# A hybrid decoder step: router and one-hots in column strips, cache pages in whole transfers on two queues, exponentials in place

## The chip, the cores and the metric

The kernel runs on one core of a Trainium2 chip. The metric is the device time of one execution in microseconds (us), the median over several runs; lower is better. The engines are TensorE (PE, with its weight loads PEld), VectorE (DVE), ScalarE (ACT), GpSimd (POOL) and SyncE (SP), which only issues DMAs. ACT and POOL issue DMAs too.

## What is computed

Two layers of a decoder for a prompt of 1024 rows and 8 sample rows, D = 1024, all float32. Cut to what the change touches:

```python
# even layer, sample rows: the cache lies in pages of 128 rows, 8 pages for each of 8 samples
kidx_all = concat([gather_pages(kidx_pool, page_table), ki])        # 64 columns a row
rel   = relu(einsum('bthd,bsd->bths', qi, kidx_all))                # indexer; then top-k of the keys
logits = einsum('bthgd,btnhd->bthgn', q, k_sel) * HEAD_DIM**-0.5 + bias
p = softmax(logits);  o = einsum('bthgn,btnhd->bthgd', p, v_sel)    # a kv row has 128 + 128 columns
# odd layer, sample rows: three branches on three caches
kc, vc = nsa_compress_kv(concat([gather_pages(cmp_pool, page_table), kvc]), ...)
# selected blocks of gather_pages(slc_pool, page_table); the last 512 rows of win_buf
# prompt rows: the same two attentions, in blocks of 128 queries
# after each mixer: mixture of 16 experts, the two best of the best group of four
s = sigmoid(x @ w_router)                                           # (1032, 16)
slot_tok = zeros(n_blocks * 128).at[dest].set(tok)                  # tokens sorted by expert, in blocks of 128
y_slots = map(expert_block, (block_e, slot_tok))                    # only blocks that hold tokens need work
y = segment_sum(y_slots[dest] * wts, tok)
```

## The kernel before

The program is a chain of stages. Each has one block in which every engine runs its own instruction list, with semaphores between them; at its end semaphores are cleared and all engines meet at a barrier. So nothing of a stage starts before the last engine has ended the one ahead, and a stage costs what its slowest engine or queue takes. The order on each engine is the order in which the code is written.

The places that the change touches:

- `stage_project` (L687, even layer) multiplies the 1032 modulated rows by a weight in column chunks. SP stores the results `z_cols` (L711) and loads later chunks `w_cols` (L684).
- `stage_modulate` (L458), where it is followed by a router: for each tile of 128 rows PE transposes eight 128x128 pieces (L597), ACT copies them to `featT_ffn` (L529), and PE multiplies the tile before by the router's weight (L1883), 16 columns wide; a float32 matmul leaves two records in the trace.
- `stage_route` (L1923) turns the scores into block numbers. SP issues nine transfers of 2 MB there, the first experts' weights (L1916). DVE makes one-hots, PE sums them (L2024). In layer 0, ACT also fills the 15 blocks of `y_slots` that may get no work with zeros (L1986), and waits for them.
- `sample_logits` (L1397) runs for the caches named a, slc and win. For each sample `b`, SP reads a page number and issues transfers of the page (`page_loads`, L1644 to L1651): keys `s_K`, values `s_V`, and for a the indexer keys `s_Ki`, so three a page for a and two for slc; win has four keys and four values a sample. K and Ki are double buffered: SP waits for the transposes of `b - 2`. PE transposes the keys (L1503, L1511), ACT and DVE copy, PE multiplies (L1519, L1527). A loop (`turns`, L129) holds the samples.
- `stage_compress` (L3235): for each sample SP loads 8 pages of 128 x 256 into one of two buffers (L3292), PE transposes 16 pieces (L3322), DVE and ACT copy.
- `AttendUnits` (L899), the prompt attention of both layers. Unit `n`: PE's logits (L932), DVE's masked logits and maximum (`largest`, L953 to L958) into `lg[n % 2]`, ACT's exponentials (L969 to L975) into `prob[n % 2]`, PE's transposes of `prob` (L941).

Of the kernel before, what the change touches and what calls it, by code (L numbers as in the profile page):

```python
# [457 lines left out]
def stage_modulate(nc, G, layer, gain_dram, first, rows_dram=None, following=None, router=None):  # L458
# [3 lines left out]
    with ExitStack() as c:  # L462
# [19 lines left out]
        with nc.Block() as block:  # L482
# [21 lines left out]
            @block.gpsimd  # L504
            def _(pool):
                pool.memset(ss[:, :, :], 1.0).then_inc(ss_filled, 1)
                if router is not None:
                    router.gpsimd(pool)

            @block.scalar  # L510
            def _(act):
# [26 lines left out]
                for t in range(1, NM):  # L538
                    copy_tile(t)
                if router is not None:  # L540
                    router.scores(act)
# [48 lines left out]
            def _(pe):  # L590
                for t in range(NM):
# [11 lines left out]
                if router is not None:  # L603
                    pe.wait_ge(copied, NM)
                    router.logits(pe, featT, TILES, NB)
# [81 lines left out]
def stage_project(nc, G, W, prompt_rows, sample_rows):  # L687
# [4 lines left out]
    with ExitStack() as c:  # L692
# [4 lines left out]
        z_summed, copied_dve, copied_act, s_copied, stored0, stored1 = sems = \  # L697
            signals(nc, c, "z_summed z_copied_dve z_copied_act z_s_copied z_stored0 z_stored1")
# [200 lines left out]
class AttendUnits:  # L899
# [3 lines left out]
    def __init__(self, nc, c):  # L903
# [5 lines left out]
        self.prob = [tile_of(nc, c, f"prob{i}", [P, 1024]) for i in range(2)]  # L909
# [26 lines left out]
    def turn(self, pe, n, blocks, ident):  # L936
# [3 lines left out]
        for j in range(blocks):  # L940
            last = pe.transpose(self.t_ps[:, j, :], self.prob[n % 2][:, j * P:(j + 1) * P], ident[:, :])  # L941
# [455 lines left out]
def sample_logits(nc, G, st, name, load_keys, n_tiles, branch, V, kidx=None):  # L1397
# [11 lines left out]
    with ExitStack() as c:  # L1409
        K = [tile_of(nc, c, f"s_K{i}", [P, n_tiles, P]) for i in range(TURN)]  # L1410
        Ki = [tile_of(nc, c, f"s_Ki{i}", [P, n_tiles, HD]) for i in range(TURN)]
# [10 lines left out]
        sems = signals(nc, c, "keys_loaded0 keys_loaded1 kidx_loaded0 kidx_loaded1 staged k_transposed kT_copied "  # L1422
                              "ki_transposed kiT_copied l_summed l_copied r_summed r_copied l_stored sp_passed pe_passed")
        keys_loaded, kidx_loaded = sems[0:2], sems[2:4]
        (staged, k_transposed, kT_copied, ki_transposed, kiT_copied, l_summed, l_copied, r_summed, r_copied,
         l_stored, sp_passed, pe_passed) = sems[4:]
        spans = [(a, min(a + 512, past)) for a in range(0, past, 512)]

        with nc.Block() as block:

            @block.sync
            def _(sp):
                def one(i, s):
                    b = i * TURN + s
                    if has(i, s, TURN, TURN):

                        sp.wait_ge(k_transposed, b - 1)
                        sp.sem_inc(sp_passed, 1)
                        if kidx:
                            sp.wait_ge(ki_transposed, b - 1)  # L1440
                            sp.sem_inc(sp_passed, 1)
                    load_keys(sp, b, K[s], V, Ki[s], keys_loaded[s], kidx_loaded[s])

                turns(sp, NB, TURN, one)
                sp.wait_ge(l_stored, stores * NB)

            @block.vector
            def _(dve):
                def one(i, s):
# [3 lines left out]
                    if kidx and has(i, s, TURN, 1):  # L1453
# [11 lines left out]
                    if has(i, s, TURN, TURN):  # L1465
# [5 lines left out]
                turns(dve, NB, TURN, one)  # L1471

            @block.scalar
            def _(act):
                def one(i, s):
# [8 lines left out]
                    if has(i, s, TURN, 1):  # L1484
# [8 lines left out]
                turns(act, NB, TURN, one)  # L1493

            @block.tensor
            def _(pe):
                def one(i, s):
                    b = i * TURN + s
                    if has(i, s, TURN, 1):
                        pe.wait_ge(kT_copied, b)  # L1500
                    pe.wait_ge(keys_loaded[s], (i + 1) * (16 * 2 * n_tiles))
                    for j in range(n_tiles):
                        last = pe.transpose(t_ps[:, j, :], K[s][:, j, :], ident[:, :])  # L1503
                    last.then_inc(k_transposed, 1)
                    if kidx:
                        if has(i, s, TURN, 1):
                            pe.wait_ge(kiT_copied, b)
                        pe.wait_ge(kidx_loaded[s], (i + 1) * (16 * n_tiles))
                        pe.sem_inc(pe_passed, 1)
# [4 lines left out]
                    if has(i, s, TURN, 1):  # L1514
# [7 lines left out]
                    if kidx:  # L1522
                        pe.wait_ge(kiT_copied, b + 1)
                        pe.wait_ge(l_copied, (b + 1) * 2)
                        pe.sem_inc(pe_passed, 1)
# [5 lines left out]
                turns(pe, NB, TURN, one)  # L1531
        clear_signals(nc, sems)


def sample_attend(nc, G, st, n_tiles, branch, V, first_key, gate, accumulate):
# [6 lines left out]
    with ExitStack() as c:  # L1542
# [9 lines left out]
        with nc.Block() as block:  # L1552
# [31 lines left out]
            def _(pe):  # L1584
# [5 lines left out]
                for b in range(NB):  # L1590
                    cols = slice(b * NH, (b + 1) * NH)
                    for j in range(n_tiles):
                        pe.matmul(o_ps[:, cols], V[:, b * n_tiles + j, :], PT[:, j, cols], start=(j == 0), stop=False)
# [50 lines left out]
def page_loads(sp, G, b, cache, sources):  # L1644


    n_pool = cache.shape[0]
    for j in range(PAGES):
        page = sp.value_load(G["pages"][0:1, bass.ds(b * PAGES + j, 1)], min_val=0, max_val=n_pool - 1)
        for dst, cache_view, sem in sources:  # L1650
            sp.dma_start(dst(j), cache_view(page)).then_inc(sem, 16)  # L1651
# [2516 lines left out]
```

## Time and profile before

| | us |
|---|---|
| median of 3 runs (5351.43 to 5359.94) | 5355.51 |
| the profiled execution | 5340.56 |
| its span in the trace | 5338.8 |
| PE busy | 3763.1 (70%) |
| DVE busy | 1782.4 (33%) |
| ACT busy | 894.4 (17%) |
| POOL busy | 514.0 (10%) |

The profiled execution is 14.95 us, or 0.28%, below the median. All times of rows are from the start of its span. A row of a timeline gives the start, the duration, the engine (with q: its DMA queue), the line, the operation with output and input, the count, and in brackets the idle time of the engine before it with what ended it.

### The profile page before, as it was taken

The numbers are of one execution on the slowest core, as the hardware profiler recorded it, in microseconds if no ns is written. First come the engines' busy times: TensorE is split into PE (matmuls) and PEld (weight loads), VectorE is DVE, ScalarE is ACT, GpSimd is POOL, SyncE is SP. The second block draws the span as 40 slices with busy tenths as digits, with TensorE's granted clock in tenths as the row PEclk, the third lists the DMA queues.
The fourth block names the chain that finished last, engine by engine and source line by source line (L and its number), as shares of the span: only waits on it lengthen the run. The fifth ranks groups of instructions, "written<-read, shape, count | busy, mean of one in ns | idle before, by whom it ended". The sixth has DMA issues, their size and how long they took to land. (4 is left out here: it accounts for less than half of the span.)

```text
span 5338.8 us, 47576 instructions
## 1 busy us (share of the span) xinstructions
PE 3763.1 (70%) x15057; PEld 2281.0 (43%) x15058; DVE 1782.4 (33%) x3980; ACT 894.4 (17%) x1631; POOL 514.0 (10%) x668
## 2 busy tenths in 40 slices
PE   5699353563187699949979999144778446879994
PEld 1344232341045344424438888143566333544442
DVE  1200577662513111140016665414544211321113
ACT  0100222220001000020013332012444200100001
POOL 0000321210000000010011111002211000000001
PEclk8899566675576799969979988565788656879997
DMA  9421210002013796231220000131000112185563
GB/s 337 157 76 58 75 34 20 20 14 61 24 38 110 270 320 227 100 119 63 77 73 28 29 29 1 39 87 40 16 17 2 52 48 70 45 319 188 189 217 134
DMA packets 280313, 510.39 MB, mean 96 GB/s; under 512 B 40933, under 2 KB 134461, under 8 KB 279368
## 3 DMA queue, kind: packets, MB, share of 16 engines
q1 hardware_dynamic: 253372, 432.66, 23.7%
q0 software_dynamic: 11648, 42.08, 2.2%
q10 hardware_dynamic: 15100, 33.22, 1.6%
q8 instruction: 104, 1.70, 0.1%
q14 instruction: 89, 0.73, 0.0%
HBM read 431.26 MB, written 80.87 MB: 96 GB/s over the span
## 5 line engine op out<-in xcount | busy, mean ns | idle before, releaser
L740 PE MATMUL z_ps<-w_cols,featT 128*128 128x438 f32 (+1 forms) x1664 | 626.4, 536 | 3.5 <-PEq L113 3.5
L740 PEld LDWEIGHTS z_ps<-w_cols,featT 128*128 128x128 f32 x1664 | 315.1, 191 | 314.1 <-issue 314.1
L2235 PE MATMUL g_ps<-wg,xT 128*128 x736 | 327.0, 598 | 1.7 <-issue 0.9
L2252 PE MATMUL y_ps<-wd,hT 128*128 x736 | 326.8, 597 | 1.3
L2235 PE MATMUL u_ps<-wu,xT 128*128 x736 | 323.4, 592 | 0.0
L2292 DVE TENSOR_TENSOR hid<-sg,u_ps 128x512 f32<-128x512 f32 x46 | 31.6, 687 | 607.6 <-PE u_ps L2235 607.6
L765 DVE COPY z_cols<-z_ps 128x438 f32<-128x438 f32 (+1 forms) x52 | 32.1, 617 | 600.5 <-PE z_ps L740 501.4
L975 ACT ACTIVATE prob<-lg,nmax 128x128 f32<-128x128 f32 (+7 forms) x192 | 143.7, 748 | 478.8 <-DVE nmax L958 473.4
L824 PE MATMUL mix_ps<-w_out_cols,featT 128*128 128x512 f32 x512 | 222.2, 594 | 0.0
L2235 PEld LDWEIGHTS g_ps<-wg,xT 128*128 128x128 f32 x736 | 141.2, 192 | 179.4 <-issue 179.4
L2235 PEld LDWEIGHTS u_ps<-wu,xT 128*128 128x128 f32 x736 | 140.0, 190 | 175.9 <-issue 175.9
L2252 PEld LDWEIGHTS y_ps<-wd,hT 128*128 128x128 f32 x736 | 136.2, 190 | 164.8 <-issue 164.8
L958 DVE CUSTOM_DVE_ANT_0 lg<-lg_ps,biased 128x128 f32<-128x128 f32 (+7 forms) x192 | 139.1, 725 | 182.5 <-PE lg_ps L932 161.5
L941 PE MATMUL t_ps<-ident,prob 128*128 128x128 f32 x816 | 149.1, 316 | 45.7 <-ACT prob L975 24.8
L949 PE MATMUL o_ps<-V,probT 128*128 128x64 f32 x576 | 104.1, 345 | 106.9 <-DVE cat L1344 106.9
L1012 DVE TENSOR_SCALAR_CACHE_REDUCE top_flag<-top_signed,top_guess 128x384 f32<-128x384 f32 (+5 forms) x186 | 175.9, 946 | 6.2
L941 PEld LDWEIGHTS t_ps<-ident,prob 128*128 128x128 f32 x816 | 115.3, 165 | 106.5 <-ACT prob L975 62.2
L1503 PE MATMUL s_t_ps<-ident,s_K 128*128 128x128 f32 x160 | 40.0, 426 | 166.7 <-DMA s_V<-in_cache_a_kv 82.8
L597 PE MATMUL hT_ps<-ident,h_tile 128*128 128x128 f32 (+1 forms) x288 | 60.8, 382 | 133.0 <-DVE h_tile L565 128.8
L824 PEld LDWEIGHTS mix_ps<-w_out_cols,featT 128*128 128x128 f32 x512 | 97.0, 191 | 127.0 <-issue 125.3
L949 PEld LDWEIGHTS o_ps<-V,probT 128*128 128x128 f32 x576 | 98.0, 258 | 117.1 <-issue 116.3
L2300 DVE COPY y_rows<-y_ps 128x512 f32<-128x512 f32 x46 | 31.8, 692 | 310.6 <-PE y_ps L2252 310.6
(731 smaller groups left out, 5825.6 us busy)
## 6 DMA issues: line engine op xcount, KB each, us to landing
wg<-in_w_expert_gate SPq DMA_DIRECT2D x32, 2048.0 KB
wu<-in_w_expert_up SPq DMA_DIRECT2D x32, 2048.0 KB, 9.7
wd<-in_w_expert_down SPq DMA_DIRECT2D x32, 2048.0 KB, 9.8
w_ada<-in_w_ada SPq DMA_DIRECT2D x24, 2048.0 KB, 17.7
y_slots<-y_rows ACTq DMA_DIRECT2D x46, 512.0 KB, 8.0
cx<-z_even SPq DMA_DIRECT2D x24, 512.0 KB, 4.7
w_cols<-in_o_w_in SPq DMA_DIRECT2D x12, 886.0 KB, 6.8
z_odd<-z_cols SPq DMA_DIRECT2D x48, 221.5 KB
```

Source lines behind the costliest of these rows:

```text
L597: last = pe.transpose(hT_ps[t % RING][:, k, 0:rows], h[t % RING][0:rows, k * P:(k + 1) * P], G["ident"][0:rows, 0:rows])
L740: last = pe.matmul(acc[q % 4][:, 0:n], featT[:, k, m * P:(m + 1) * P], w[i % 2][:, k, 0:n], start=(k == 0), stop=(k == KC - 1))
L765: dve.tensor_copy(out[i % 2][:, m, 0:n], acc[q % 4][:, 0:n]).then_inc(copied_dve, 1)
L824: last = pe.matmul(acc[q % 4][:, :], featT[:, k, m * P:(m + 1) * P], w[half][:, k, :], start=(k == 0), stop=(k == KC - 1))
L941: last = pe.transpose(self.t_ps[:, j, :], self.prob[n % 2][:, j * P:(j + 1) * P], ident[:, :])
L949: last = pe.matmul(self.o_ps[:, :], self.probT[n % 2][:, j, :], v, start=(j == 0), stop=(j == len(values) - 1))
L958: dve.tensor_tensor_reduce(self.lg[n % 2][:, 0:width], self.lg_ps[n % 2][:, 0:width], self.biased[n % 2][:, P:P + width], -1.0, 3e38, ALU. ...
L975: act.activation(self.prob[n % 2][:, 0:width], self.lg[n % 2][:, 0:width], ACT.Exp, bias=self.nmax[:, n % 2:n % 2 + 1], scale=-1.0, accum_ ...
L1012: step(dve.tensor_scalar(self.flag[:, 0:n], self.sign[:, 0:n], now[:, :].bitcast(F32), 0.0, ALU.is_ge, ALU.add, accum_out=self.count[:, :] ...
L1503: last = pe.transpose(t_ps[:, j, :], K[s][:, j, :], ident[:, :])
L2235: last = pe.matmul(ps[:, :], xT[:, j, :], wt[:, ring, j, :].rearrange("p one f -> p (one f)"), start=(j == 0), stop=(j == KC - 1))
L2252: last = pe.matmul(y_ps[:, cols], hT[:, f, :], X.down[:, ring, f, cols] .rearrange("p one f -> p (one f)"), start=(f == 0), stop=(f == FC ...
```

## The change

- Fill: the zero fill of `y_slots` in layer 0's `stage_route` is gone. Instead SP issues, as the first two things in the even `stage_project`, two copies from `x_prompt` in DRAM to the same 15 blocks (7.86 MB), and waits for them at that stage's end. The rows only have to be finite.
- Router: the weight lies in 32 columns, 16 of them zero, and is what is held; the features move. Eight matmuls go to four strips of 32 output rows (`sum_parts`); ACT copies the strips (`copy_parts`); one more matmul with stacked identities sums them and turns them (`fold_parts`), a tile later.
- One-hots of `stage_route`: strips likewise, with a copy on DVE and one more matmul.
- Pages: keys and values come as one transfer of 128 x 256 into `s_KV`, which holds all 64 pages. For a, SP loads those and POOL the indexer pages; for slc and compress SP loads the even pages and POOL the odd ones; win has one transfer a sample. The loops over samples are written out.
- Prompt attention: `exponentials` writes over `lg[n % 2]`, `prob` is gone, and `largest(n)` waits for the transposes of unit `n - 2` instead of its exponentials.

```diff
+def finite_slots(sp, G, sem):
+    at, end, n = ALWAYS * P, BLOCKS * P, 0
+    while at < end:
+        rows = min(SEQ, end - at)
+        sp.dma_start(G["y_slots"][at:at + rows, :], G["x_prompt"][0, 0:rows, :]).then_inc(sem, 16)
+        at, n = at + rows, n + 16
+    return n
...
@@ stage_project, SP
+                filling = finite_slots(sp, G, slots_filled) if fill else 0
                 for i, (c0, n) in enumerate(chunks):
...
+                if fill:
+                    sp.wait_ge(slots_filled, filling)
@@ stage_modulate, ACT
                 for t in range(1, NM):
                     copy_tile(t)
+                    if router is not None and t >= 2:
+                        router.copy_parts(act, t - 2, P)
@@ stage_modulate, PE, after the transposes of tile t + 1
                         pe.wait_ge(copied, t)
-                        router.logits(pe, featT, t - 1, P)
+                        if t >= 2:
+                            router.fold_parts(pe, t - 2, P)
+                        router.sum_parts(pe, featT, t - 1, P)
@@ Router
-        for k in range(KC):
-            last = pe.matmul(self.l_ps[0:rows, t, :], featT[:, k, t * P:t * P + rows], self.w[:, k, :],
-                             start=(k == 0), stop=(k == KC - 1))
+        if t:
+            pe.wait_ge(self.part_copied, t)
+        for k in range(KC):
+            last = pe.matmul(self.part_ps[k % 4 * 32:(k % 4 + 1) * 32, 0:rows], self.w[:, k, :],
+                             featT[:, k, t * P:t * P + rows], start=(k < 4), stop=(k >= 4))
+    def copy_parts(self, act, t, rows):
+        act.wait_ge(self.parts_summed, t + 1)
+        if t:
+            act.wait_ge(self.summed, t)
+        act.copy(self.part[:, 0:rows], self.part_ps[:, 0:rows]).then_inc(self.part_copied, 1)
+    def fold_parts(self, pe, t, rows):
+        pe.wait_ge(self.part_copied, t + 1)
+        pe.matmul(self.l_ps[0:rows, t, :], self.part[:, 0:rows], self.fold[:, :], start=True, stop=True)\
+          .then_inc(self.summed, 1)
@@ stage_route, PE
-                    last = pe.matmul(slot_ps[:, :], part_hit[q // GROUP % 2][:, q % GROUP, :], row_hit[:, q, :],
-                                     start=(q == 0), stop=(q == PAIRS - 1))
+                    last = pe.matmul(strip_ps[q % 4 * 32:(q % 4 + 1) * 32, :], row_hit[:, q, :],
+                                     part_hit[q // GROUP % 2][:, q % GROUP, :], start=(q < 4), stop=(q >= PAIRS - 4))
+                pe.wait_ge(strip_copied, 1)
+                pe.matmul(slot_ps[:, :], strip[:, :], fold[:, :], start=True, stop=True).then_inc(slots_summed, 1)
@@ AttendUnits
         if n >= 2:
-            dve.wait_ge(self.exp_done, n - 1)
+            dve.wait_ge(self.p_transposed, n - 1)
...
-        if n >= 2:
-            act.wait_ge(self.p_transposed, n - 1)
...
-        act.activation(self.prob[n % 2][:, 0:width], self.lg[n % 2][:, 0:width], ACT.Exp, bias=self.nmax[:, n % 2:n % 2 + 1],
+        act.activation(self.lg[n % 2][:, 0:width], self.lg[n % 2][:, 0:width], ACT.Exp, bias=self.nmax[:, n % 2:n % 2 + 1],
@@ sample_logits
+                for b in range(NB):
+                    load_keys(sp, b, KV, keys_loaded[b])
                 sp.wait_ge(l_stored, stores * NB)
+            @block.gpsimd
+            def _(pool):
+                for b in range(NB):
+                    if more and b >= TURN:
+                        pool.wait_ge(ki_transposed if kidx else k_transposed, b - 1)
+                    load_more(pool, b, KV, Ki[b % TURN] if kidx else None, more_loaded[b % TURN])
@@ stage_compress, SP with first = 0 and POOL with first = 1
+                for j in range(first, PAGES, 2):
+                    at = (s - 1) * PAGES + j
+                    page = eng.value_load(G["pages"][0:1, at:at + 1], min_val=0, max_val=cache.shape[0] - 1)
+                    eng.dma_start(rows[s % CROWS][:, j, :], cache[page]).then_inc((rows_loaded, more_loaded)[first][s % CROWS], 16)
```

On SP at the start of `sample_logits` for cache a, before (a `TENSOR_LOAD` with the two `ISA` behind it reads a page number, the other `ISA` sets an address):

```order
L1649 TENSOR_LOAD pages
L1649 ISA x2
L1651 ISA
L1651 DMA s_K_6930<-in_cache_a_kv 128x128
L1651 ISA
L1651 DMA s_V<-in_cache_a_kv 128x128
L1651 ISA
L1651 DMA s_Ki_6932<-in_cache_a_kidx 128x64
```

and after, on SP:

```order
L1667 TENSOR_LOAD pages
L1667 ISA x2
L1668 ISA
L1668 DMA s_KV<-in_cache_a_kv 128x256
L1667 TENSOR_LOAD pages
```

and after, on POOL, which had nothing to do in this stage:

```order
L1668 DMA s_Ki_6870<-in_cache_a_kidx 128x64
L1667 TENSOR_LOAD pages
L1667 ISA x2
L1668 ISA
L1668 DMA s_Ki_6870<-in_cache_a_kidx 128x64
```

Three transfers behind one page number on SP became one on SP and, behind a page number of its own, one on POOL.

On PE in layer 0's modulate stage with the router, the first tiles, before (`hT_ps` is the bank of the transposes, `r_l_ps` that of the router's sums):

```order
L597 MATMUL hT_ps_9663<-ident,h_tile_9657 128x128 x8
L597 MATMUL hT_ps_9664<-ident,h_tile_9658 128x128 x8
L1883 MATMUL r_l_ps<-w_router_sb,featT_ffn 128x16 x8
L597 MATMUL hT_ps_9665<-ident,h_tile_9659 128x128 x8
L1883 MATMUL r_l_ps<-w_router_sb,featT_ffn 128x16 x8
```

and after:

```order
L601 MATMUL hT_ps_10010<-ident,h_tile_10004 128x128 x8
L1915 MATMUL r_part_ps<-featT_ffn,w_router_sb 32x128 x8
L601 MATMUL hT_ps_10011<-ident,h_tile_10005 128x128 x8
L1929 MATMUL r_l_ps<-r_fold,r_part_sum 128x16
L1915 MATMUL r_part_ps<-featT_ffn,w_router_sb 32x128 x8
```

with, on ACT, a copy of strips behind each copy of a tile:

```order
L529 COPY featT_ffn<-hT_ps_10009 128x8x128
L1923 COPY r_part_sum<-r_part_ps 128x128
L529 COPY featT_ffn<-hT_ps_10010 128x8x128
L1923 COPY r_part_sum<-r_part_ps 128x128
L529 COPY featT_ffn<-hT_ps_10011 128x8x8
```

A fold that waits for ACT now stands between the transposes of one tile and the router's sums.

On SP at the start of the even `stage_project`, after:

```order
L701 DMA y_slots<-in_x_prompt 64x16384
L701 DMA y_slots<-in_x_prompt 64x14336
L731 DMA z_even<-z_cols_1105 128x438 x8
L692 DMA w_cols_840<-in_e_w_in 128x4x438 x2
```

The two copies moved ahead of the first stores, which headed this list before.

## Rows read from the trace of the kernel before

**Rows 1.** The table by stretch: busy time and records per engine, granted clock, DMA.

```profile
core 0: us, PE busy (x) PEld busy (x) DVE busy (x) ACT busy (x) POOL busy (x), PEclk, DMA share, GB/s
219.00:522.00 303.00, 301.80 (x876) 148.60 (x876) 18.69 (x35) 15.70 (x30) 0.05 (x1) 0.99 0.17 60
1226.00:1385.00 159.00, 64.93 (x224) 31.39 (x224) 23.29 (x56) 16.60 (x24) 0.00 (x0) 0.64 0.26 69
4203.00:4208.00 5.00, 1.83 (x22) 1.56 (x22) 1.99 (x9) 0.00 (x0) 0.00 (x0) 0.50 0.49 210
4236.00:4360.00 124.00, 44.20 (x112) 17.81 (x112) 11.37 (x32) 8.10 (x8) 0.00 (x0) 0.58 0.25 70
```

**Rows 2.** The waits of PE: tile, line, awaited; us in total, times, longest.

```profile
PE s_t_ps L1503 <- DMA s_V<-in_cache_a_kv: 82.8, 8, 21.6
...
PE s_t_ps L1503 <- DMA s_V<-in_cache_d_slc: 70.7, 8, 19.4
...
PE cmp_t_ps L3322 <- DMA cmp_rows<-in_cache_d_cmp: 52.9, 8, 15.1
...
PE s_t_ps L1503 <- DMA s_V<-in_cache_d_win: 13.2, 6, 8.6
```

**Rows 3.** Timeline of layer 0's route stage, to PE's first expert work.

```profile
1709.68 0.33 SPq L1975 DMA_DIRECT2D b_router_sb<-in_b_router  x1
1710.59 58.77 ACTq L1986 DMA_DIRECT2D y_slots<-zero_rows  x15
1784.83 1.94 PE L2223 MATMUL xT_ps<-ident,xb 128*128 128x128 f32 x8 [46.29 <-PEq L113]
```

**Rows 4.** Timeline of layer 1's route stage, which has no fill.

```profile
4678.16 0.33 SPq L1975 DMA_DIRECT2D b_router_sb<-in_b_router  x1
4710.44 0.14 DVE L2135 TENSOR_SCALAR moe_plan<-r_end 1x1 int32<-1x1 f32 x1
4713.24 4.34 SPq L1916 DMA_DIRECT2D wd<-in_w_expert_down  x1
4719.28 1.94 PE L2223 MATMUL xT_ps<-ident,xb 128*128 128x128 f32 x8 [12.30 <-PEq L113]
```

**Rows 5.** Timeline of cache a's logits: SP's first pages, and PE for two samples.

```profile
1229.46 0.35 SPq L1651 DMA_DIRECT2D s_K<-in_cache_a_kv  x1
1231.61 0.34 SPq L1651 DMA_DIRECT2D s_K<-in_cache_a_kv  x1
1262.29 1.94 PE L1503 MATMUL s_t_ps<-ident,s_K 128*128 128x128 f32 x8 [6.61 <-DMA s_V<-in_cache_a_kv]
1281.38 1.97 PE L1503 MATMUL s_t_ps<-ident,s_K 128*128 128x128 f32 x8 [8.67 <-DMA s_V<-in_cache_a_kv]
```

**Rows 6.** Timeline of compress: SP's pages, and one sample's transposes.

```profile
3491.35 37.93 SPq L3292 DMA_DIRECT2D cmp_rows<-in_cache_d_cmp  x34
3510.62 3.68 PE L3322 MATMUL cmp_t_ps<-ident,cmp_rows 128*128 128x128 f32 x16 [5.53 <-DMA cmp_rows<-in_cache_d_cmp]
```

**Rows 7.** Timeline of POOL at the combine stage: two gathers of 128 rows.

```profile
5283.72 0.94 POOL L2336 DMA_INDIRECT m_y<-y_slots,moe_idx  x1 [62.93 <-PEq L2321]
5284.96 0.94 POOL L2336 DMA_INDIRECT m_y<-y_slots,moe_idx  x1 [0.30 <-issue]
```

**Rows 8.** The list of DMA issues: count, KB each, median us from issue to landing.

```profile
m_y<-y_slots,moe_idx POOLq DMA_INDIRECT x36, 5.6
...
s_V<-in_cache_a_kv SPq DMA_DIRECT2D x64, 64.0 KB, 1.8
```

**Rows 9.** Timeline of one tile of modulate with router; strips in project.

```profile
1697.68 3.43 PE L1883 MATMUL r_l_ps<-w_router_sb,featT_ffn 128*128 128x16 f32 x16
1697.93 1.01 ACT L529 COPY featT_ffn<-hT_ps 128x1024 f32<-128x1024 f32 x1 [4.00 <-PE hT_ps L597]
...
268.56 1.68 PE L643 MATMUL smp_part_ps<-w_cols,smp_T 128*32 128x438 f32 x16
```

**Rows 10.** Costliest groups of the page: the masked logits of prompt attention.

```profile
L958 DVE CUSTOM_DVE_ANT_0 lg<-lg_ps,biased 128x128 f32<-128x128 f32 (+7 forms) x192 | 139.1, 725 | 182.5 <-PE lg_ps L932 161.5
```

More of the change, by code:

```diff
@@ L507, in _ @@
                 if router is not None:
-                    router.gpsimd(pool)
+                    router.gpsimd(pool, G)
             @block.scalar
@@ L1450, in one @@
                     b = i * TURN + s
-                    if kidx and has(i, s, TURN, 1):
+                    if kidx and b:
                         dve.wait_ge(r_summed, b)
@@ L1469, in one @@
                     dve.tensor_copy(L[s][:, past:past + 1], new_ps[:, 0:1]).then_inc(l_copied, 1)
-                turns(dve, NB, TURN, one)
+                for b in range(NB):
+                    one(b // TURN, b % TURN)
             @block.scalar
@@ L1491, in one @@
                            .then_inc(l_stored, 16)
-                turns(act, NB, TURN, one)
+                for b in range(NB):
+                    one(b // TURN, b % TURN)
             @block.tensor
@@ L1498, in one @@
                     b = i * TURN + s
[L1499 removed]
+                    if b:
                         pe.wait_ge(kT_copied, b)
[L1501 removed]
+                    pe.wait_ge(keys_loaded[b], 16 * keys)
+                    if more and not kidx:
+                        pe.wait_ge(more_loaded[s], (i + 1) * (16 * more))
                     for j in range(n_tiles):
[L1503 removed]
+                        last = pe.transpose(t_ps[:, j, :], KV[:, b * n_tiles + j, 0:KVW], ident[:, :])
                     last.then_inc(k_transposed, 1)
                     if kidx:
[L1506 removed]
+                        if b:
                             pe.wait_ge(kiT_copied, b)
[L1508 to L1509 removed]
+                        pe.wait_ge(more_loaded[s], (i + 1) * (16 * more))
                         for j in range(n_tiles):
@@ L1529, in one, with sample_attend @@
                           .then_inc(r_summed, 1)
-                turns(pe, NB, TURN, one)
-        clear_signals(nc, sems)
-def sample_attend(nc, G, st, n_tiles, branch, V, first_key, gate, accumulate):
+                for b in range(NB):
+                    one(b // TURN, b % TURN)
+        clear_signals(nc, sems + keys_loaded, more_loaded if more else ())
+def sample_attend(nc, G, st, n_tiles, branch, KV, first_key, gate, accumulate):
     ident, row_bias = G["ident"], G["row_bias"]
@@ L1641, in sample_concat, with page_loads @@
         clear_signals(nc, sems)
[L1644 to L1651, printed above, removed]
+def page_loads(eng, G, b, pages, cache, dst, sem):
+    for j in pages:
+        at = b * PAGES + j
+        page = eng.value_load(G["pages"][0:1, at:at + 1], min_val=0, max_val=cache.shape[0] - 1)
+        eng.dma_start(dst(j), cache[page]).then_inc(sem, 16)
 def stage_even_sample(nc, G):
@@ L1860, in __init__, with stack_identities @@
         self.s = tile_of(nc, c, "moe_s", [P, NT, NEXP])
+def stack_identities(pool, step, G, sem, fold, n):
+    step(pool.tensor_copy(fold, G["ident"][:, 0:n]), sem)
+    for g in range(1, 4):
+        step(pool.tensor_tensor(fold, fold, G["ident"][:, g * 32:g * 32 + n], ALU.add), sem)
 class Router:
@@ L3263, in stage_compress, with load_pages @@
          v_T, v_copied, w_cleared, w_loaded) = sems[10:]
-        LOADS = [1] + [PAGES] * NB
-        def rows_count(s):
-            return 16 * sum(LOADS[s % CROWS:s + 1:CROWS])
+        LOADS = [1] + [PAGES // 2] * NB
+        MORE = [0] + [PAGES // 2] * NB
+        def load_pages(eng, first):
+            for s in range(1, CSEQ):
+                if s >= CROWS:
+                    for i in range(4):
+                        eng.wait_ge(bank_T[i], s - CROWS + 1)
+                for j in range(first, PAGES, 2):
+                    at = (s - 1) * PAGES + j
+                    page = eng.value_load(G["pages"][0:1, at:at + 1], min_val=0, max_val=cache.shape[0] - 1)
+                    eng.dma_start(rows[s % CROWS][:, j, :], cache[page]).then_inc((rows_loaded, more_loaded)[first][s % CROWS], 16)
         with nc.Block() as block:
@@ L3284, in _ @@
                           .then_inc(w_loaded, 16)
-                for s in range(1, CSEQ):
-                    if s >= CROWS:
-                        for i in range(4):
-                            sp.wait_ge(bank_T[i], s - CROWS + 1)
-                    for j in range(PAGES):
-                        page = sp.value_load(G["pages"][0:1, (s - 1) * PAGES + j:(s - 1) * PAGES + j + 1], min_val=0,
-                                             max_val=cache.shape[0] - 1)
-                        sp.dma_start(rows[s % CROWS][:, j, :], cache[page]).then_inc(rows_loaded[s % CROWS], 16)
+                load_pages(sp, 0)
             @block.gpsimd
```

164 lines of the change are left out of this document (77 added, 87 removed).

## The prediction

> **What bounds the kernel now.** I read the table by stretch first, for the stages that the diff touches, then the waits of PE, then timelines. PE is busy 70% of the span, but that is a mean over stages with other limits. The even projection is bound by PE: 301.80 of 303.00 us busy, the DMA engines 0.17 busy [rows 1]. The logits of cache a and of slc are not: PE works 64.93 of 159 us and 44.20 of 124 us, the DMA engines are about a quarter busy [rows 1], and what PE waits for is a page: 82.8 us in a, 70.7 in slc, 52.9 in compress, 13.2 in win [rows 2]. A page lands 1.8 us after its issue [rows 8], and SP's pages of cache a follow each other at 1231.61 - 1229.46 = 2.15 us [rows 5], 17.2 for eight. So PE waits for SP to issue, not for bytes. With barriers between stages, time saved on that queue is time of the kernel, until the next limit.
>
> The second place is between the route stage and the experts. In layer 0 from the stage's first issue to PE's first expert work it takes 1784.83 - 1709.68 = 75.15 us [rows 3], in layer 1 4719.28 - 4678.16 = 41.12 [rows 4]. Only layer 0 has the fill, whose issues alone hold ACT's queue for 58.77 us [rows 3].
>
> **The fill.** Removing it makes layer 0 like layer 1: 75.15 - 41.12 = 34.0 us off. It comes back as 7.86 MB beside the even projection. A DRAM to DRAM copy of 4.19 MB in the trace (the window cache, to its output) moves at 210 GB/s with a DMA share of 0.49 [rows 1], so the fill is about 37 us of such traffic under 303 us of PE work with a share of 0.17: I cost it at nothing. The cover is PE's work; SP's stores and chunk loads behind it on the queue are not due in the stage's first tens of us. Without cover it costs up to its 37 us, and nothing is gained.
>
> **One-hots of the route stage.** PE's sums get shorter, DVE gets a copy and a fold to wait for. In layer 1 DVE ends at 4710.44 + 0.14, but SP's ninth weight load is issued until 4713.24 + 4.34 = 4717.6, and PE starts 1.7 us later [rows 4]. DVE has 7 us to spare: nothing either way.
>
> **The router.** A tile takes ACT 4.00 + 1.01 = 5.01 us now, PE-bound: 3.43 of it are 16 router records of 0.214 [rows 9]. As strips, from the 16 records of 438 columns in 1.68 us [rows 9] at the full clock, 16 of 128 columns take 1.68 x 128 / 438 = 0.49, at half the clock 0.98. But PE and ACT now wait for each other in a ring: transposes 1.95 (the form is in [rows 5]), copy of the tile 1.01, copy of the strips, fold 2 x 0.214 = 0.43, strips 0.98. The strips' copy has an eighth of the elements: between 0.13 and 1.01 [rows 9], I take 0.3. Sum 4.67 against 5.01: 0.34 x 8 tiles, less the longer tail, 2 us a stage, 4 in both; bounds 8 gained to 8 lost.
>
> **Pages, the unknown price.** SP's single transfers have a price: 34 pages in 37.93 us, 1.12 each [rows 6]. POOL's direct transfers don't occur. Its nearest row is a gather of 128 rows: 0.94 us, the next 5284.96 - 5283.72 = 1.24 later [rows 7]. A page needs a read of its number as well; on SP that and the rest of the instructions are 1.12 - 0.35 = 0.77 [rows 5, 6]. So POOL's page costs p = 1.24 if the read hides, 1.24 + 0.77 = 2.01 if nothing does. I take 1.45, nearer the gather, which has an index fetch and descriptors for 128 rows in it already. Its landing takes between SP's 1.8 and the gather's 5.6 [rows 8]; I take 3.7.
>
> *Cache a.* PE's chain without waits is (159 - 82.8) / 8 = 9.5 us a sample; the seven later waits are (82.8 - 21.6) / 7 = 8.7 [rows 1, 2]. Period 18.3, and the two starts shown are 19.1 apart [rows 5]. After: PE 9.5, SP 8 x 1.12 = 9.0, POOL 8p = 11.6, which is then what is late. Seven periods save 7 x (18.3 - 11.6) = 46.7; the first page set 17.2 + 1.8 - 11.6 - 3.7 = 3.7. Sum 50. With p = 1.24 and 1.8: 66. With 2.01 and 5.6: 12.
>
> *slc.* Chain (124 - 70.7) / 8 = 6.7, waits (70.7 - 19.4) / 7 = 7.3, period 14.0 [rows 1, 2]. After: SP 4.5, POOL 4p = 5.8, PE 6.7 becomes the bound. 7 x 7.3 + (14.0 + 1.8 - 5.8 - 3.7) = 57; ends 60 and 44.
>
> *Compress.* Transposes 3.68 [rows 6], waits (52.9 - 15.1) / 7 = 5.4 [rows 2], period 9.1. With two buffers, a load of 4p + 3.7 and 3.68 of transposes alternate: (5.8 + 3.7 + 3.68) / 2 = 6.6. 7 x 2.5 plus 1.3 for the first set: 19; ends 31 and 0.
>
> *win.* One issue where eight stood: of 13.2 us [rows 2] I take 5, between 0 and 11.
>
> On this a page of the Trainium skill speaks against the change: "DMA: Bandwidth & Descriptors", section "Issuing engines are not separate DMA queues", says that issuing from several engines saves only the sequencers' time, usually small beside the transfers. Here the rows show the sequencer's time as the large part, 17.2 us of issues for landings of 1.8. If the page's usual case held, the pages would gain nothing (rival 3).
>
> **Exponentials in place.** `largest(n)` now waits for the transposes of `n - 2`. PE runs them ahead of the logits of `n`, for which `largest(n)` waits anyway: 161.5 of its 182.5 us of idle time end with those [rows 10]. Nothing. If that cover were gone, it would cost the transposes' length on some units.
>
> **Sum.** 34 + 4 + 50 + 57 + 19 + 5 = 169 against the profiled execution of 5340.56: 5171. That execution is 14.95 below the median of the runs, so on the median's scale 5355.5 - 169 = 5186.
>
> **Rivals.**
> 1. *POOL's page is dear* (p from 1.7 to 2.4). At 2.01 with landings of 5.6 the sum is 34 + 4 + 12 + 44 + 0 + 5 = 99, so 5256. For it: reading the number and issuing stand in one instruction list, and nothing in the rows shows them overlapping. Against: SP's own page, read and all, takes 1.12 [rows 6].
>    The same page of the skill, section "Anatomy of one DMA — SWDGE (gpsimd) path", fits 2.0 us plus bytes / 436e3 per transfer on POOL's path. As a pitch that is an estimated 2.1 to 2.3 a page, and the sum would come to about 5257; the gathers at 1.24 [rows 7] say that it is no pitch.
> 2. *The fill is not hidden*: the two copies delay the stores or the chunk loads behind them, or the route stage stays long for another reason. 34 back: 5220. Against: the DMA share of 0.17 [rows 1].
> 3. *The bytes bound the page stages*: four stages gain nothing, 38 is left, 5317. Against: 69 and 70 GB/s in them, 210 in another stretch [rows 1].
> 4. *POOL holds each page until it has landed* (slower). Cache a then goes by 8 x 5.6 = 44.8 a sample, slc and compress by 22.4: a 7 x 26.5 + 25.8 = 211 lost, slc 7 x 8.4 + 6.6 = 65, compress 7 x 13.3 + 11.6 = 105, against 43 gained elsewhere: 338 lost, 5694. The point from which POOL decides for slower is p of about 2.8: there a and compress lose 38 + 21, slc gains 18, the rest 43. Against: two gathers 1.24 apart with landings of 5.6 overlap [rows 7, 8].
>
> **How the numbers follow.** About 0.2%, or 11 us, is what a measurement of this kernel can tell from no change. Forecast (p from 1.24 to 1.7, the fill hidden) 0.62, 5186; rival 1 0.17, 5256; rival 2 0.08, 5220; rival 3 0.04, 5317; still cheaper than all lower ends (below 5150) 0.02; p by chance at 2.7 to 2.9, about 5355, 0.03; rival 4 0.04. Faster 0.62 + 0.17 + 0.08 + 0.04 + 0.02 = 0.93, same 0.03, slower 0.04. The low end is all lower prices at once, 34 + 4 + 66 + 60 + 31 + 5 = 200, 5155, and a little for win and the router: 5150. The high end is rival 1 at 2.01. Outside lie rivals 3 and 4, the cases of 0.02 and 0.03, and some 0.04 of rival 1: 0.17.
>
> **What would show it.** The fill: PE's first expert work in layer 0 some 41 us after the stage's first issue, and the even projection still about 303 us. Pages: PE's waits for them near 15 to 20 us in a, its starts 11.6 apart; 6.7 in slc with hardly a wait left; POOL's page issues 1.45 apart. Router: starts of tiles 4.7 apart. Route: PE's last idle time ended by the same thing as in layer 1. In prompt attention, the idle time ahead of the masked logits unchanged. The prediction is wrong above all if POOL's pages follow each other at over 2 us, or if the projection grows by more than 10.

## The result

The changed kernel takes 5140.62 us (median of 4 runs, 5137.27 to 5142.99), the kernel before 5353.47 beside it: a ratio of 0.9606, 95% interval 0.9584 to 0.9627. That is 213 us less. The forecast was 169 less, 5186, and the low end of the range, 5150, lies 9 us above the result: the six stages that were forecast to gain all did, and the size was too small.

The stages, from the first to the last instruction of each in the two profiled executions (5340.56 and 5142.99); modulate is taken to ACT's last copy of a tile:

| | before | after | less | forecast |
|---|---|---|---|---|
| route to experts, layer 0 | 75.2 | 41.7 | 33.5 | 34 |
| logits of cache a | 158.3 | 87.1 | 71.2 | 50 |
| logits of slc | 121.9 | 50.8 | 71.1 | 57 |
| compress | 131.1 | 106.3 | 24.7 | 19 |
| logits of win | 40.9 | 33.9 | 7.0 | 5 |
| modulate with router, both | 106.3 | 97.5 | 8.8 | 4 |
| even prompt attention | 670.6 | 690.6 | -20.0 | 0 |
| NSA prompt attention | 571.5 | 567.6 | 4.0 | 0 |

The first six rows make 216. The seventh, which the forecast has at nothing, goes the other way by 20; the experiments show what that is.

The table by stretch of the changed kernel, to set beside [rows 1]: the even projection, the logits of a, and those of slc.

```profile
core 0: us, PE busy (x) PEld busy (x) DVE busy (x) ACT busy (x) POOL busy (x), PEclk, DMA share, GB/s
218.00:521.00 303.00, 301.62 (x876) 148.70 (x876) 18.74 (x35) 15.70 (x30) 0.31 (x1) 0.99 0.24 86
1245.00:1332.00 87.00, 56.26 (x224) 25.55 (x224) 22.74 (x56) 16.37 (x23) 34.49 (x64) 0.81 0.44 126
4119.00:4170.00 51.00, 28.13 (x112) 12.43 (x112) 11.19 (x31) 8.10 (x8) 17.18 (x32) 0.82 0.58 170
```

The projection is as long as before, with the DMA share up from 0.17 to 0.24 by the fill. In a and slc PE runs the same 224 and 112 records in 56.26 instead of 64.93 us and in 28.13 instead of 44.20: the granted clock rose from 0.64 to 0.81 and from 0.58 to 0.82. That is a gain that no edit makes directly.

The waits of PE for pages, to set beside [rows 2]:

```profile
PE cmp_t_ps L3370 <- DMA cmp_rows<-in_cache_d_cmp: 30.1, 8, 13.8
...
PE s_t_ps L1524 <- DMA s_KV<-in_cache_a_kv: 14.9, 3, 13.4
...
PE s_t_ps L1524 <- DMA s_KV<-in_cache_d_slc: 11.6, 1, 11.6
...
PE s_t_ps L1524 <- DMA s_KV<-in_cache_d_win: 7.1, 1, 7.1
```

In slc only the first sample waits, in a nearly so.

POOL's pages, from the timeline (two of a with 32 KB, two of slc with 128 KB), and from the list of DMA issues (count, KB each, median us to landing):

```profile
1249.23 0.53 POOL L1668 DMA_DIRECT2D s_Ki<-in_cache_a_kidx  x1 [0.58 <-issue]
1250.38 0.53 POOL L1668 DMA_DIRECT2D s_Ki<-in_cache_a_kidx  x1 [0.61 <-issue]
...
4121.80 0.54 POOL L1668 DMA_DIRECT2D s_KV<-in_cache_d_slc  x1 [0.62 <-issue]
4122.94 0.54 POOL L1668 DMA_DIRECT2D s_KV<-in_cache_d_slc  x1 [0.60 <-issue]
```

```profile
s_KV<-in_cache_d_slc POOLq DMA_DIRECT2D x32, 128.0 KB, 2.9
...
s_Ki<-in_cache_a_kidx POOLq DMA_DIRECT2D x64, 32.0 KB, 2.2
```

One page of POOL costs 1.14 to 1.15 us, whatever its size, and lands 2.2 or 2.9 us after its issue. [Rows 7] have a gather at 1.24, and [rows 8] its landing at 5.6; I had taken 1.45 and 3.7, with 1.24 as the lower end.

### The profile page after: what moved, and what is told of

Read it like the earlier page. It is cut to its first block and busy times, and to the rows that moved or that the text cites. A ratio compares the mean times of both kernels' runs of the same rounds, so it can differ in the third digit from the quotient of the medians.

```text
span 5141.1 us, 47159 instructions
## 1 busy us (share of the span) xinstructions
PE 3711.1 (72%) x15097; PEld 2222.1 (43%) x15098; DVE 1781.8 (35%) x3982; ACT 898.0 (17%) x1649; POOL 585.4 (11%) x812
## 5 line engine op out<-in xcount | busy, mean ns | idle before, releaser
L994 ACT ACTIVATE lg<-lg,nmax 128x128 f32<-128x128 f32 (+7 forms) x192 | 143.7, 748 | 481.8 <-DVE nmax L979 481.6
L979 DVE CUSTOM_DVE_ANT_0 lg<-lg_ps,biased 128x128 f32<-128x128 f32 (+7 forms) x192 | 139.1, 725 | 186.7 <-PE lg_ps L953 165.9
L962 PE MATMUL t_ps<-ident,lg 128*128 128x128 f32 x816 | 152.1, 321 | 44.0 <-ACT lg L994 24.6
L962 PEld LDWEIGHTS t_ps<-ident,lg 128*128 128x128 f32 x816 | 117.4, 167 | 105.7 <-ACT lg L994 61.5
L801 ACT COPY z_cols<-z_ps 128x438 f32<-128x438 f32 (+1 forms) x52 | 27.3, 525 | 610.4 <-PE z_ps L762 610.4
```

Of the source, the lines that this page charges most:

```text
L962: last = pe.transpose(self.t_ps[:, j, :], self.lg[n % 2][:, j * P:(j + 1) * P], ident[:, :])
L979: dve.tensor_tensor_reduce(self.lg[n % 2][:, 0:width], self.lg_ps[n % 2][:, 0:width], self.biased[n % 2][:, P:P + width], -1.0, 3e38, ALU. ...
L994: act.activation(self.lg[n % 2][:, 0:width], self.lg[n % 2][:, 0:width], ACT.Exp, bias=self.nmax[:, n % 2:n % 2 + 1], scale=-1.0, accum_ou ...
```

## The experiments

`c_after` and `c_after2` are the changed kernel as it is, `c_before` is the kernel before, `e_exp` is the kernel before with one edit, `e_better` and `e_better_again` have three moves and `e_better2` four; each of the others is the changed kernel with one edit. `c_after` to `e_sp` ran on one chip, `c_before` to `e_better` on a second and the last four on a third, each group with the kernel before beside it. A difference of a few us between groups is within the intervals.

| run | median, us | ratio to before | 95% interval |
|---|---|---|---|
| c_after | 5133.22 | 0.9585 | 0.9551 to 0.9619 |
| e_prob | 5128.83 | 0.9583 | 0.9556 to 0.9611 |
| e_exp | 5353.83 | 0.9994 | 0.9982 to 1.0006 |
| e_sp | 5223.88 | 0.9744 | 0.9709 to 0.9779 |
| c_before | 5355.30 | one run | |
| e_fill | 5170.30 | 0.9667 | 0.9638 to 0.9695 |
| e_router | 5149.60 | 0.9629 | 0.9600 to 0.9658 |
| e_better | 5109.16 | 0.9551 | 0.9521 to 0.9581 |
| c_after2 | 5133.87 | 0.9589 | 0.9559 to 0.9619 |
| e_onehot | 5136.03 | 0.9592 | 0.9565 to 0.9619 |
| e_better_again | 5103.85 | 0.9541 | 0.9515 to 0.9567 |
| e_better2 | 5101.67 | 0.9534 | 0.9504 to 0.9563 |

### The exponentials, and the 20 us of the even prompt stage

`c_after` is the changed kernel again.

> The changed kernel once more, as it is. In the first profile its even prompt attention took 690.6 us against 670.6 before, with PE busy 345.5 instead of 325.4 us there on the same instructions. Theory A (the phase in which the chip grants the clock there differs from execution to execution, whatever the kernel): the stage may come out anywhere from 670 to 692 here. Theory B (the exponentials in place do it): 690 again. The whole: 5140, within 10.

`e_prob` gives the exponentials their own tile back, `e_exp` takes it from the kernel before, `c_before` is the kernel before again.

```diff
--- e_prob
+        self.prob = [tile_of(nc, c, f"prob{i}", [P, 1024]) for i in range(2)]
...
-            dve.wait_ge(self.p_transposed, n - 1)
+            dve.wait_ge(self.exp_done, n - 1)
...
+        if n >= 2:
+            act.wait_ge(self.p_transposed, n - 1)
...
-        act.activation(self.lg[n % 2][:, 0:width], self.lg[n % 2][:, 0:width], ACT.Exp, bias=self.nmax[:, n % 2:n % 2 + 1],
+        act.activation(self.prob[n % 2][:, 0:width], self.lg[n % 2][:, 0:width], ACT.Exp, bias=self.nmax[:, n % 2:n % 2 + 1],
```

> The changed kernel with the exponentials back in a tile of their own, and both old waits. Theory A: no difference beyond what the same kernel shows from run to run, 5140 within 12, the even prompt stage anywhere from 670 to 692. Theory B: the stage takes 671, NSA's prompt stage 571, and the kernel is some 16 to 20 us faster than the changed one, 5122.

> The kernel before with the exponentials written over the logits and nothing else. Theory A: the time of the kernel before, 5340 to 5360. Theory B: 16 to 20 us above it, 5370, the even prompt stage 690.

> The kernel before once more, for the profile of its even prompt attention: 670.6 us in the first one, which with 5340.56 was a short execution among 5338 to 5366. If the length of that stage differs by execution, whatever the kernel, it lies anywhere from 670 to 692 here; if the tile of its own kept it short, 671.

The even prompt stage in the table by stretch: the changed kernel of the first result, `c_before`, and `e_prob`.

```profile
531.00:1222.00 691.00, 345.86 (x1264) 230.62 (x1264) 446.19 (x1199) 158.55 (x333) 163.68 (x166) 0.61 0.09 32
```

```profile
530.00:1214.00 684.00, 340.68 (x1264) 229.31 (x1264) 446.72 (x1199) 157.86 (x332) 164.09 (x166) 0.61 0.10 32
```

```profile
532.00:1203.00 671.00, 323.66 (x1264) 218.19 (x1264) 446.63 (x1199) 157.67 (x332) 163.75 (x166) 0.62 0.10 33
```

The same 1264 records of PE take 324 to 346 us; DVE, ACT and POOL are equal to a fraction of a us. With the tile of its own the stage took 670.6, 670.9 and 684.3 us in the three profiles that have it; in place, 671.0 to 690.6 in eleven. So 671 comes with either, and 684 with a tile of its own. But nine of the eleven lie at 682 or more and only one of the three, so the profiles alone do not decide it. The whole kernel is the sharper test: `e_exp` is 0.9994 of the kernel before, so between 10 us faster and 3 us slower, and `e_prob` lies 4 us from `c_after`, whose own runs spread over 22. Theory B, with its 20 us, falls; the stage's length differs from execution to execution. The profile of before that the prediction rests on happened to be one with a short stage, some 14 us under that of `c_before`, about what that execution lay under the median. Why the clock is granted differently there from one execution to the next stays open.

DVE's new wait is seen in the rows as well. The masked logits of the changed kernel, with the idle time ahead of them, to set beside [rows 10]:

```profile
L979 DVE CUSTOM_DVE_ANT_0 lg<-lg_ps,biased 128x128 f32<-128x128 f32 (+7 forms) x192 | 139.1, 725 | 186.7 <-PE lg_ps L953 165.9
```

It is 186.7 us instead of 182.5, and 185.9 in `c_before`; the transposes, for which `largest(n)` now waits, end 1.0 us of it. The cover of PE's logits held.

### One queue for all pages

`e_sp`: whole pages as in the change, all issued by SP.

```diff
+                sp.dma_start(KV[:, b * PAGES + j, :], kv_cache[page]).then_inc(sem, 16)
+                sp.dma_start(Ki[:, j, :], ki_cache[page]).then_inc(sem_i, 16)
...
-                    load_more(pool, b, KV, Ki[b % TURN] if kidx else None, more_loaded[b % TURN])
...
-            page_loads(sp, G, b, range(0, PAGES, 2), slc_cache, lambda j: KV[:, b * PAGES + j, :], sem)
+            page_loads(sp, G, b, range(PAGES), slc_cache, lambda j: KV[:, b * PAGES + j, :], sem)
...
-                for j in range(first, PAGES, 2):
+                for j in range(PAGES):
...
-                load_pages(pool, 1)
```

> The changed kernel with whole pages, but every page on SP: for cache a the indexer page is issued right behind the key and value page, for slc and compress SP issues all eight. If the price of an issue and the second queue count: about 1.6 us a page in a, so 13 a sample against 9.5 of the changed kernel, 8 x 1.1 = 8.8 in slc against 5 to 6.7, 8.9 a sample in compress against 5.6; some 30 + 28 + 22 = 80 us slower, 5220. If one whole transfer in place of two did the work and a second queue adds little, as where transfers and not their issue are long: under 15 us slower.

It came out 91 us slower than `c_after` on the same chip, where 80 were expected. Stages: a 121.9 (158.3 before, 87.1 after), slc 82.5 (121.9, 50.8), compress 130.5 (131.1, 106.3). So of the 167 us in these three stages 76 are the work of one transfer fewer a page, none of it in compress, where a page was one transfer already, and 91 that of the second queue. The 76 hold a little of the written-out loops too: in slc SP's pages before follow each other after 1.63 us, inside the loop after 1.74, and in `e_sp` after 1.12, so of the 39 us there some 33 are the transfer and some 4 the loop. The table by stretch of `e_sp` for a and slc, and PE's waits:

```profile
1236.00:1358.00 122.00, 69.77 (x224) 31.95 (x224) 22.73 (x56) 16.59 (x24) 0.00 (x0) 0.64 0.33 90
4174.00:4256.00 82.00, 41.98 (x112) 15.99 (x112) 10.80 (x31) 8.10 (x8) 0.00 (x0) 0.56 0.37 106
```

```profile
PE s_t_ps L1526 <- DMA s_KV<-in_cache_a_kv: 41.4, 8, 17.6
PE s_t_ps L1526 <- DMA s_KV<-in_cache_d_slc: 34.0, 8, 15.1
```

The clock is back at 0.64 and 0.56 and PE's records at 69.77 and 41.98 us, with the tile layout of the changed kernel. In these stages it is the waits, not the layout, that go with the lower clock. PE's chain without waits is (82 - 34.0) / 8 = 6.0 us a sample here, (51 - 11.6) / 8 = 4.9 in the changed kernel, 6.7 before [rows 1, 2].

### The fill

`e_fill`: the fifteen stores back on ACT in layer 0's route stage, the two copies out of the projection.

```diff
-                stage_project(nc, G, W, G["z_even"][LEAD:Z_S], G["z_even"][Z_S:Z_S + NB], True)
+                stage_project(nc, G, W, G["z_even"][LEAD:Z_S], G["z_even"][Z_S:Z_S + NB])
...
+                    for k in range(BLOCKS - ALWAYS):
+                        act.dma_start(rest[:, k, :, :], zero_rows[:, :].unsqueeze(1).broadcast_to([P, D // 256, 256]))\
+                           .then_inc(outputs_filled, 16)
```

> The changed kernel with the zero fill back on ACT in layer 0's route stage and no copies in the even projection. If the fill is hidden in the projection: from the route stage's first issue to PE's first expert work about 75 us again instead of 41.6, the projection 303 as it is, the kernel 33 us slower than the changed one, about 5167. If the projection or anything behind it paid for the copies: less than 33 slower.

It is 30 to 37 us above the three medians of the changed kernel, which belong to other groups; the stage itself is the sharper test. Layer 0's route stage in the changed kernel and in `e_fill`:

```profile
1653.24 0.33 SPq L2022 DMA_DIRECT2D b_router_sb<-in_b_router  x1
...
1694.93 1.94 PE L2265 MATMUL xT_ps<-ident,xb 128*128 128x128 f32 x8 [15.92 <-PEq L113]
```

```profile
1631.37 0.33 SPq L2023 DMA_DIRECT2D b_router_sb<-in_b_router  x1
...
1707.42 1.94 PE L2278 MATMUL xT_ps<-ident,xb 128*128 128x128 f32 x8 [50.59 <-PEq L113]
```

41.7 against 76.1 us, and the projection 302.9 against 303.2. The cover held.

### The router's strips, and a shorter ring

`e_router` has the router's logits of the kernel before.

```diff
+            last = pe.matmul(self.l_ps[0:rows, t, :], featT[:, k, t * P:t * P + rows], self.w[:, k, :],
+                             start=(k == 0), stop=(k == KC - 1))
...
-                        router.copy_parts(act, t - 2, P)
...
-                            router.fold_parts(pe, t - 2, P)
-                        router.sum_parts(pe, featT, t - 1, P)
+                        router.logits(pe, featT, t - 1, P)
```

> The changed kernel with the router's logits of the kernel before (the strips in the route stage stay). By the ring of copies and folds as I costed it, 2 us a stage: 4 us slower than the changed kernel. By the stage times of the first three profiles, 53 before and 45 to 49 after: 8 to 16 us slower, 5142 to 5150, with a clock of 0.5 to the end of the stage where the strips let it rise in the last tiles.

Its two stages take 52.5 and 53.6 us, those of the changed kernel 49.1 and 48.5 in the first profile and 44.7 to 46.0 in the next two; the kernel's median is 9 to 16 us above the changed one's three, in other groups and with intervals that overlap, so it is the stages that show it. PE in the changed kernel's first such stage:

```profile
1631.44 1.08 PE L1915 MATMUL r_part_ps<-featT_ffn,w_router_sb 128*32 128x128 f32 x16
1632.45 1.97 PE L601 MATMUL hT_ps<-ident,h_tile 128*128 128x128 f32 x8
1635.78 0.58 PE L1929 MATMUL r_l_ps<-r_fold,r_part_sum 128*128 128x16 f32 x2 [1.36 <-ACT r_part_sum L1923]
1636.29 1.08 PE L1915 MATMUL r_part_ps<-featT_ffn,w_router_sb 128*32 128x128 f32 x16
...
1640.93 0.64 PE L1915 MATMUL r_part_ps<-featT_ffn,w_router_sb 128*32 128x128 f32 x16
...
1644.26 0.65 PE L1915 MATMUL r_part_ps<-featT_ffn,w_router_sb 128*32 128x128 f32 x16
```

The ring is there, 4.85 us a tile with PE waiting 1.36 for ACT. In the last tiles the records take 0.64 instead of 1.08 and a tile 3.33: there the clock has risen (granted 0.57 from 1608 to 1640, 0.87 from 1640 to 1648). In `e_router` the tiles stay 5.0 apart to the last, at the lower clock:

```profile
1600.00:1634.00 34.00, 33.23 (x175) 33.01 (x175) 8.41 (x8) 6.40 (x8) 0.00 (x0) 0.50 0.13 52
```

PE hardly waits there, 33.23 of 34.00 us are busy, and the granted clock is 0.50; in the changed kernel PE was busy 20.53 of the 32 us before the clock rose. So a stage without waits does not have the higher clock by that alone. What brings it here, no run shows.

`e_better` shortens the ring and makes two other moves.

```diff
-                    copy_tile(t)
                     if router is not None and t >= 2:
                         router.copy_parts(act, t - 2, P)
+                    copy_tile(t)
...
-                for e in range(RINGS):
+                for e in range(RINGS - 1):
                     for m in range(3):
                         X.load(sp, m, e)
@@ stage_experts
+                for m in range(3):
+                    X.load(sp, m, RINGS - 1)
@@ stage_compress, SP, the four loads of cmp_w_sb behind
+                load_pages(sp, 0)
                 sp.wait_ge(w_cleared, 2)
```

> The changed kernel with three moves. ACT copies the strips of a tile ahead of the next tile instead of behind it, so that the fold finds them: 1.36 us of PE's wait a tile go, 9 us a stage, 18 in both. The third expert's weights are issued at the start of the experts' stage instead of the end of the route stage, so that its barrier does not wait for them: from 41.5 us to about 32, 9 a layer, 18 in both. In compress SP issues the pages ahead of the four weight loads, which take its queue 8.5 us: 8 us. Together 44 us faster than the changed kernel, about 5092. If the experts' first weights or the weight loads of compress are then what is late, 20 to 30.

The kernel takes 5109 where 5092 was expected. The first move did what was expected: 36.2 and 36.3 us a stage. The second gave 3 and 2 us instead of 9 a layer, the third about 2 instead of 8. From `e_better`: the end of layer 0's route stage, and compress where the eight samples end.

```profile
1653.91 1.64 SPq L1961 DMA_DIRECT2D wd<-in_w_expert_down  x1
...
1662.33 0.96 POOL L1964 DMA_INDIRECT xb<-h_rows,slots  x1 [0.30 <-issue]
...
1662.92 0.14 DVE L2177 TENSOR_SCALAR moe_plan<-r_end 1x1 int32<-1x1 f32 x1
...
1672.66 1.94 PE L2267 MATMUL xT_ps<-ident,xb 128*128 128x128 f32 x8 [13.15 <-PEq L113]
```

```profile
3414.30 7.61 SPq L3338 DMA_DIRECT2D cmp_w_sb<-in_d_cmp_w  x4
...
3419.36 3.65 PE L3372 MATMUL cmp_t_ps<-ident,cmp_rows 128*128 128x128 f32 x16 [6.63 <-DMA cmp_rows<-in_cache_d_cmp]
3426.95 24.22 PE L3385 MATMUL cmp_c_ps<-cmp_rawT,cmp_w_sb 128*128 128x289 f32 x92 [3.94 <-issue]
```

SP has issued its last weight at 1655.6 and DVE is done at 1663.1, but the barrier opens only at 1672.6. What is between is POOL's second gather, issued at 1662.33 and landed at 1671.09; PE starts 1.6 us after that landing here, and 1.5 us after it in `e_better_again` and `e_better2`. So behind SP's loads POOL's gather seems to have stood, 2 to 3 us earlier; no run leaves it out. In compress the weights are now last: the fourth lands at 3426.86, PE has waited 3.94 us and starts at 3426.95. The ring of two buffers is as it was.

Beside the changed kernel on one chip:

> The changed kernel again, to stand beside the next three on one chip: 5133 to 5141.

> The three moves (strips copied first, third expert's weights issued later, weights of compress last) again, beside the changed kernel on the same chip. In the first look modulate was 36.2 a stage, the route to the experts 38.5 and 39.2, compress 103: 20 + 5 + 2, so 24 to 30 us under the changed kernel.

All eight timed runs of the three moves lie between 5100.5 and 5113.5, all eight of `c_after` and `c_after2` between 5120.5 and 5143.9. The moves are worth 24 to 30 us, and this is a version faster than both kernels.

`e_better2` adds one edit to it.

```diff
+                    if b + 1 < NB:
+                        turn_keys(b + 1)
                     if kidx:
                         pe.wait_ge(kiT_copied, b + 1)
...
+                turn_keys(0)
```

> The same with PE turning the keys of the next sample in cache a's logits ahead of the indexer's matmuls, where it waits 1.5 us a sample for DVE's copy of the logits. If that wait is then covered: 7 x 1.1 = 8 us less in that stage, 78. If the wait is only moved behind ACT's copy of the keys, which comes after the indexer's copy on ACT: no gain, 86, or a few us more.

The stage took 88.0 us, no less. PE now waits elsewhere:

```profile
1258.05 1.06 PE L1523 MATMUL s_t_ps<-ident,s_KV 128*128 128x128 f32 x8 [3.41 <-DMA s_KV<-in_cache_a_kv]
...
1272.99 1.88 PE L1541 MATMUL s_l_ps<-s_KT,s_Qb 128*8 128x512 f32 x4 [1.58 <-ACT s_KT L1496]
```

It is ACT's copy, as the second branch of the expectation said, and SP's page. In the changed kernel's logits of cache a three things stand close together: SP takes 71.5 us for 64 pages, so 8.9 a sample, POOL 1265.28 - 1256.12 = 9.2, and PE's starts are (1322.63 - 1256.10) / 7 = 9.5 apart. A shorter PE alone has next to nothing left to gain.

### The one-hots

`e_onehot` has the one-hot sums of the kernel before in the route stage.

```diff
-                    last = pe.matmul(strip_ps[q % 4 * 32:(q % 4 + 1) * 32, :], row_hit[:, q, :],
-                                     part_hit[q // GROUP % 2][:, q % GROUP, :], start=(q < 4), stop=(q >= PAIRS - 4))
+                    last = pe.matmul(slot_ps[:, :], part_hit[q // GROUP % 2][:, q % GROUP, :], row_hit[:, q, :],
+                                     start=(q == 0), stop=(q == PAIRS - 1))
...
-                pe.wait_ge(strip_copied, 1)
-                pe.wait_ge(folded, 4)
-                pe.matmul(slot_ps[:, :], strip[:, :], fold[:, :], start=True, stop=True).then_inc(slots_summed, 1)
```

> The changed kernel with the one-hot sums of the kernel before in the route stage. If SP's weight loads end that stage: DVE ends some 3 us later, PE's first expert work comes 41.5 us after the stage's first issue as with the strips, no difference in the time. If DVE's end counts: 3 us a layer, 6 in all.

```profile
1647.23 0.33 SPq L2022 DMA_DIRECT2D b_router_sb<-in_b_router  x1
...
1678.99 0.14 DVE L2171 TENSOR_SCALAR moe_plan<-r_end 1x1 int32<-1x1 f32 x1
1684.29 2.97 SPq L1961 DMA_DIRECT2D wd<-in_w_expert_down  x1
1689.20 1.94 PE L2259 MATMUL xT_ps<-ident,xb 128*128 128x128 f32 x8 [13.63 <-PEq L113]
```

DVE's end comes 31.9 us after the stage's first issue instead of 29.3, PE's first work 42.0 instead of 41.7, and the kernel is 2 us from `c_after2`. The strips shorten a path that does not set the end.

## Why the prediction missed

**Right.** The fill: 33.5 of 34.0 us, hidden in the projection. The one-hots: nothing. The exponentials: nothing in the whole kernel. That a whole page and a second queue each shorten the issue on which PE waits is shown by `e_sp`: 76 and 91 us. None of the four rivals came; what came is the case below 5150, to which I gave 0.02.

**The term that failed first: POOL's page.** I bounded its price by 1.24 and 2.01 us and took 1.45, from a gather; it is 1.14. The gather keeps POOL 0.94 us, the plain transfer 0.53, so 1.24 was the price of another instruction and no lower end. The trace had the nearer row: a page on SP, number read and all, at 1.12 [rows 6], which I named only as an argument against rival 1. Here both engines take a page in nearly the same time, POOL at 32 KB as at 128 KB. With 1.14, the measured landing of 2.2 and PE's 9.5, my own sum for cache a is 7 x (18.3 - 9.5) + 17.2 + 1.8 - 9.1 - 2.2 = 69 instead of 50; the stage gave 71.

On that price the Trainium skill's "DMA: Bandwidth & Descriptors", section "Anatomy of one DMA — SWDGE (gpsimd) path", with 2.0 us plus bytes / 436e3 gives an estimated 2.1 and 2.3 us. That is close to the landing of 2.2 here, 0.6 under the one of 2.9, and far from the pitch of 1.14. The same page's section "Issuing engines are not separate DMA queues" calls the issue time that several issuing engines save usually small; this case is not the usual one, as `e_sp` puts the second queue at 91 us.

**The second: PE's chain held constant.** I took 6.7 us a sample in slc from a stage in which PE mostly waited, at a granted clock of 0.58, and made it the new bound. With the waits gone the clock is at 0.82 and the chain at (4163.94 - 4126.66) / 7 = 5.3 from the first and the third of these starts:

```profile
4126.66 1.94 PE L1524 MATMUL s_t_ps<-ident,s_KV 128*128 128x128 f32 x8 [11.63 <-DMA s_KV<-in_cache_d_slc]
4129.79 3.57 PE L1539 MATMUL s_l_ps<-s_KT,s_Qb 128*8 128x512 f32 x4 [1.19 <-ACT s_KT L1496]
...
4163.94 1.09 PE L1524 MATMUL s_t_ps<-ident,s_KV 128*128 128x128 f32 x8
...
4166.95 1.88 PE L1539 MATMUL s_l_ps<-s_KT,s_Qb 128*8 128x512 f32 x4 [1.91 <-ACT s_KT L1496]
```

The same eight transposes take 1.94 us at 1.2 GHz and 1.09 at 2.4, the granted clock in the two stretches being 0.50 and 1.00; the four records of the logits take 3.57 and 1.88. My sum with 5.3 and the measured page is 7 x (14.0 - 5.3) + 14.0 + 1.8 - 4.6 - 2.9 = 69 instead of 57; 71 came. Of the 12 the page's price and landing alone, with the chain left at 6.7, would have given 2. `e_sp`, where waits return, has the lower clock back.

**Smaller.** Compress: (4.6 + 2.9 + 3.65) / 2 = 5.6 us a sample instead of 6.6, and its starts are (3449.37 - 3410.17) / 7 = 5.6 apart. My sum is then 28 instead of 19; the stage gave 25. The router: the ring is as I drew it, at 4.85 instead of 4.67, but with the clock of the last tiles the two stages give 9 to 16 in place of 4. With these, and the 7 measured in win, in the sum it is 34 + 9 + 69 + 69 + 28 + 7 = 216, and 5355.5 - 216 = 5139.5. The 9 and the 7 in it are measured, so only the rest is my sum mended, and that it meets the median to 1 us is in part luck: a came out 2 above its term, slc 2 above and compress 3 below.

**The range.** Its low end was the sum of all lower prices, and the one price in which three terms share was too high by 0.1 us at its lowest; that PE itself could get faster was in no case. Against the terms of the low end slc came out 11 us better, a 5, router and win together 7, compress 6 worse. So POOL's price and landing made the forecast itself too small, and PE's chain in slc did most to take the result out of the range.

## What to carry to other kernels

A stage that waits for pages can be bound by the issuing engine's pace, each page a number read and a transfer; count issues times pitch before bytes, and take the pitch from the nearest row of the same instruction sequence, even on another engine, rather than from another instruction on the same one. When a wait goes away, do not keep the busy time of the engine behind it: read the granted clock in that stretch, and cost its chain at both levels; which of the two will be granted no row of before told. Before an early finish is credited, list what else the barrier waits for: here SP's loads stood behind DVE, and behind them, as it seems, POOL's gather.

## What was not expected of the hardware

A plain transfer with a number read costs POOL 1.14 us a page at 32 KB and at 128 KB, against 1.12 on SP, and lands in 2.2 and 2.9 us. In the end of the route stage a POOL gather that nobody in the stage waits for seems to hold the barrier until it has landed: 9.4 us lie between the end of its issue at 1663.3 and PE's start, and the landing is 1.5 to 1.6 us before that start in three profiles; it was not tried without it. And one stage of the kernel, with the same instructions, takes 671 to 691 us by the clock that it is granted in an execution.
